# Full attention with side products in quarters, a scaled query and an early reciprocal

## The edit

- The side products of the loop are no longer given out by halves. Every step makes a quarter-unit piece (12 matmuls, four of the eight weight tiles) directly behind its scores, and every even step another one behind the turn. Their number is the same.
- ScalarE copies a finished half out between the two exponentials (every fourth step, at 2), behind the scaling (at 3) or behind the high part (at 0).
- The queries are multiplied by SCALE where their projection is copied out in the windowed attention. So the exponential has no scale and takes the negated maximum as its bias, and the 128 multiplications of that maximum (line 1465) are gone.
- The reciprocals of the two sums are two instructions; the first stands ahead of the second exponential's wait.
- ScalarE's scaling of the first map stands ahead of the high part of the values (step 2) and of the logarithm and root (step 4); before, it stood behind them.

```diff
@@ Side.out
-            def out(self, act, turn, k, half, unit, gate=False):
+            def out(self, act, turn, k, half, unit, gate=False, scale=1.0):
...
-                                     scale=0.5 if gate else 1.0).then_inc(q["side_out"], 1)
+                                     scale=0.5 if gate else scale).then_inc(q["side_out"], 1)
@@ attend_window, ScalarE
                     def side_out(n):
-                        side.out(act, 0, n // 2, n % 2, side_unit(n // 2))
+                        is_q = U_BQ <= side_unit(n // 2) < U_BK
+                        side.out(act, 0, n // 2, n % 2, side_unit(n // 2), scale=SCALE if is_q else 1.0)
@@ attend_full
                 FIRST, LAST = 3, 5
-                side_steps = [n for n in range(STEPS) if n % 2 == 0 or n % NT in (3, 5)]
-                assert FIRST + len(side_steps) + LAST == 2 * UNITS
-                half_of = {n: FIRST + i for i, n in enumerate(side_steps)}
+                QUARTERS = [(n, slot) for n in range(STEPS) for slot in ((0, 1) if n % 2 == 0 else (0,))]
+                assert FIRST + len(QUARTERS) // 2 + LAST == 2 * UNITS
+                part_of = {key: (FIRST + i // 2, i % 2) for i, key in enumerate(QUARTERS)}
@@ attend_full, TensorE
+                    def side_part(n, slot):
+                        half, second = part_of[n, slot]
+                        for c in range(4 * second, 4 * second + 4):
+                            side.part(pe, 0, half // 2, half % 2, c)
...
                         scores(n)
+                        side_part(n, 0)
                         if m == 2:
                             turn_values(h)
                         if m == 4 and h:
                             sum_squares(h - 1)
-                        if n in half_of:
-                            side_half(half_of[n])
                         if n:
                             turn(n - 1)
-                        if n % 2 and n >= 3:
+                        if n % 2 == 0:
+                            side_part(n, 1)
+                        elif n >= 3:
                             sum_values((n - 3) // 2)
@@ attend_full, ScalarE
                         for c in range(2):
-                            act.wait_ge(q["bias"], START + 2 * n + c + 1)
+                            act.wait_ge(q["negmax"], START + 2 * n + c + 1)
                             act.wait_ge(q["turned"], START + max(n - 1, 0))
-                            nc.scalar.activation(p[c][:], flat(pairs[c]), ACT.Exp, scale=SCALE, bias=st[:, 1, c:c + 1],
+                            nc.scalar.activation(p[c][:], flat(pairs[c]), ACT.Exp, bias=st[:, 0, c:c + 1],
                                                  accum_out=st[:, 2, c:c + 1]).then_inc(q["exped"], 1)
+                            if c == 0 and n % 4 == 2:
+                                side_out(part_of[n, 0][0])
+                        act.wait_ge(q["recip0"], START + n + 1)
+                        nc.scalar.activation(p[0][:], p[0][:], ACT.Copy, scale=st[:, 3, 0:1]).then_inc(q["scaled"], 1)
                         if m == 2:
                             high_values(h)
                         if m == 4 and h:
                             to_root(h - 1)
-                        act.wait_ge(q["recip"], START + n + 1)
-                        nc.scalar.activation(p[0][:], p[0][:], ACT.Copy, scale=st[:, 3, 0:1]).then_inc(q["scaled"], 1)
-                        if n in half_of:
-                            side_out(half_of[n])
+                        if n % 4 == 3:
+                            side_out(part_of[n, 0][0])
...
+                        if n % 4 == 0:
+                            side_out(part_of[n, 0][0])
@@ attend_full, VectorE
-                            dve.wait_ge(q["negmax"], START + 2 * n + c + 1)
-                            nc.vector.tensor_scalar(st[:, 1, c:c + 1], st[:, 0, c:c + 1], SCALE, None, ALU.mult)\
-                                .then_inc(q["bias"], 1)
+                        dve.wait_ge(q["exped"], START + 2 * n + 1)
+                        nc.vector.reciprocal(st[:, 3, 0:1], st[:, 2, 0:1]).then_inc(q["recip0"], 1)
...
                         dve.wait_ge(q["exped"], START + 2 * n + 2)
-                        nc.vector.reciprocal(st[:, 3, :], st[:, 2, :]).then_inc(q["recip"], 1)
-                        dve.wait_ge(q["recip"], START + n + 1)
+                        nc.vector.reciprocal(st[:, 3, 1:2], st[:, 2, 1:2]).then_inc(q["recip1"], 1)
+                        dve.wait_ge(q["recip1"], START + n + 1)
```

More of the change, by code:

```diff
@@ L143, in build_program @@
             "sined", "rotated", "hi", "lo", "v_in", "v_turned", "v_hi", "v_lo", "z_in", "tanh", "z_gate",
-            "scored", "negmax", "bias", "exped", "recip", "nlam", "scaled", "mixed", "turned", "a_hi", "a_lo",
-            "summed", "copied", "squared", "total", "log", "root", "normed", "gated", "stored"] + SIDE)
+            "scored", "negmax", "exped", "recip0", "recip1", "nlam", "scaled", "mixed", "turned", "a_hi",
+            "a_lo", "summed", "copied", "squared", "total", "log", "root", "normed", "gated", "stored"] + SIDE)
         AHEAD["prep"] = SIDE_AHEAD_IN
```

## The program it belongs to

```python
SEQ, D_MODEL, B_HEADS, B_QK_DIM, B_V_DIM = 1024, 1024, 4, 64, 128
proj = jnp.einsum('bsd,de->bse', rmsnorm(x, norm_g[l]), w_in[l])   # all branches, b_q, b_k, b_v, b_z among them
# full attention, four heads, two score maps (c = 0, 1) for each
q, k = apply_rope(q, cos, sin), apply_rope(k, cos, sin)
s = jnp.einsum('bqhcd,bkhcd->bhcqk', q, k) * B_QK_DIM ** -0.5
p = jax.nn.softmax(s, axis=-1)
a = p[:, :, 0] - lam * p[:, :, 1]
o = jnp.einsum('bhqk,bkhe->bqhe', a, v)
o = rmsnorm(o, sub_g) * (1.0 - lam_init)
y_b = jnp.einsum('bse,ed->bsd', o * jax.nn.silu(b_z), w_bo_b[l])
```

## Baseline

| | before |
|---|---|
| median of 3 runs | 3130.03 us (3124.94 to 3136.96) |
| profiled execution | 3130.03 us, span 3128.1 us |
| TensorE busy | 2750.6 us (88%) |
| VectorE busy | 1625.1 us (52%) |
| ScalarE busy | 1129.4 us (36%) |
| GpSimd busy | 1374.7 us (44%) |
| mean granted TensorE clock | 0.949 |
| exponentials of the full attention, line 1370 | 128, from 479.9 to 2328.6 us (64 for each layer) |

### Profiler output for the unedited kernel

How to read it: one execution, slowest core, us unless ns; L and a number is a source line. 1 busy time by engine, 2 the same in 40 slices (tenths; PEclk the granted TensorE clock), 3 DMA queues, 4 the chain that set the end, 5 groups by cost and what they waited for, 6 DMA issues and landing times. The chain is left out here.

```text
span 3128.1 us, 40207 instructions
## 1 busy us (share of the span) xinstructions
PE 2750.6 (88%) x15402; PEld 2252.0 (72%) x15402; DVE 1625.1 (52%) x1923; ACT 1129.4 (36%) x1862; POOL 1374.7 (44%) x1226
## 2 busy tenths in 40 slices
PE   6989988888889978899879999888898898798995
PEld 4868776777667768777667778676776777687774
DVE  5147536666567262475241665466655854334643
ACT  3024324566354313331111343255553551234211
POOL 4354334332379641155353632533324886203551
PEclk8999999999999989999989999999999999899997
DMA  5252233221345445653233422422213544456432
GB/s 182 82 143 88 88 96 96 80 86 57 115 144 180 135 126 157 200 189 118 76 130 101 136 95 68 130 82 81 68 61 118 189 158 128 143 154 243 128 114 74
DMA packets 393831, 378.42 MB, mean 121 GB/s; under 512 B 90528, under 2 KB 332832, under 8 KB 393632
## 3 DMA queue, kind: packets, MB, share of 16 engines
q1 hardware_dynamic: 356384, 293.97, 31.4%
q10 hardware_dynamic: 37248, 81.80, 7.0%
HBM read 247.70 MB, written 127.99 MB: 120 GB/s over the span
## 5 line engine op out<-in xcount | busy, mean ns | idle before, releaser
L263 PE MATMUL pair<-h_hi,w_hi 128*128 128x512 f32 x1792 | 738.9, 412 | 108.1 <-PEq L200 43.5
L243 POOL TENSOR_TENSOR w_hi<-w_stage,masks 128x256 fp32r<-128x256 f32 x432 | 414.0, 988 | 795.3 <-PE pair L263 643.0
L263 PE MATMUL pair<-h_lo,w_hi 128*128 128x512 f32 x1792 | 711.2, 397 | 0.0
L263 PE MATMUL pair<-h_hi,w_lo 128*128 128x512 f32 x1792 | 710.8, 397 | 0.0
L263 PEld LDWEIGHTS pair<-h_hi,w_hi 128*128 128x128 f32 x1792 | 345.5, 193 | 221.9 <-issue 90.6
L263 PEld LDWEIGHTS pair<-h_hi,w_lo 128*128 128x128 f32 x1792 | 344.0, 192 | 75.5
L263 PEld LDWEIGHTS pair<-h_lo,w_hi 128*128 128x128 f32 x1792 | 345.0, 193 | 72.5 <-issue 5.5
L248 POOL TENSOR_TENSOR w_lo<-w_stage,w_hi 128x256 fp32r<-128x256 f32 x432 | 350.7, 844 | 8.5
L278 ACT ACTIVATE ev<-pair 128x512 f32<-128x512 f32 x224 | 132.3, 591 | 536.4 <-PE pair L263 536.3
L214 PE MATMUL pair<-h_hi,w_hi 128*128 128x512 f32 x576 | 182.4, 398 | 45.2 <-DVE h_lo L590 24.8
L1370 ACT ACTIVATE diff_p<-pair,diff_stat 128x1024 f32<-128x1024 f32 x128 | 142.8, 1116 | 192.5 <-DVE diff_stat L1465 185.1
(11 more groups left out here) (281 smaller groups left out, 5031.6 us busy)
## 6 DMA issues: line engine op xcount, KB each, us to landing
w_stage<-in_w_in SPq DMA_DIRECT2D x132, 512.0 KB, 4.1
proj<-ev ACTq DMA_DIRECT2D x132, 512.0 KB, 2.7
gate<-proj SPq DMA_DIRECT2D x48, 512.0 KB, 3.5
prep_x<-proj SPq DMA_DIRECT2D x24, 512.0 KB, 3.4
resid<-xT SPq DMA_DIRECT2D x16, 512.0 KB, 8.6
diff_vx<-proj SPq DMA_DIRECT2D x16, 512.0 KB, 3.2
prep_g<-gc_rows SPq DMA_DIRECT2D x16, 512.0 KB, 5.5
qd_t<-prep_eg SPq DMA_DIRECT2D x16, 512.0 KB, 2.6
```

Source lines behind the costliest of these rows:

```text
L243: last = nc.gpsimd.tensor_tensor(w_hi[s][:, part], w_stage[s][:, part], bcast(ones, PIECE), ALU.mult)
L263: last = nc.tensor.matmul(bank(self.banks[half]), a[s][:, c, :], b[:, c, w], start=(c == 0 and n == 0), stop=(c == KC - 1 and n == 2))
```

## A guess before measuring

TensorE was taken as the busy engine, 68 of 80 us a head; +1.5 us per layer, +3 us for two, slightly more than returned by tighter reductions and a steadier clock, gave 3128 us, between 3096 and 3152.

## Timing with the edit

Slower: a run takes 0.95% more time than it did.

The kernel with the change takes 3156.82 us (median of 4 runs, 3156.65 to 3158.28) against 3128.26 us before (median of 4); ratio 1.0095, 95% interval [1.0079, 1.011]. It is 0.95% slower. The profiled execution took 3159.4 us, its span is 3157.5 us, the mean granted clock 0.942 against 0.949.

What follows compares the result with a forecast made beforehand.

Steps and rivals of the forecast that it cites:

- waits of about 6 us for the low part of the values: Step 2 of each head: TensorE ready 5.3 us into the step, low part of the values done at 11.4.
- about 7 us for the logarithm: Step 4: the turn waits for the logarithm, now behind the scaling with half the side work ahead; 1.7 us before.
- 16 us of idle time in a middle head: Each of the two middle heads: TensorE idle 16 us in place of 12, so +4 us a head.
- 3 us for the bank in step 6: Step 6: a wait of 3 us for the side products' bank, whose copy is behind a late exponential.
- the waits at the low part of the step before: Steps without a side product, and before the turn of the values (3.0 us a head): these waits are removed.
- The start of the loop: Start of each layer's loop: gains 2.5 us.
- a steadier clock may return a little: Whole kernel: tighter reductions and a steadier clock return a little more than the +3 us of two layers.
- slow side: Late reductions, exponentials and scalings add up: all eight heads take 4 us more, only the starts return 5 us; 3157 us.
- The first head: First head of a layer: has no root, so 2 us less.
- the last head at 2 us less: Last head of a layer: has no rotations, so 2 us less.
- The sum of 1.5 us a layer: Loop of each layer: 8 - 6.5 = +1.5 us, with two layers +3 us.
- The fast side: Waits for the values and the root stay near 3 us: 8 x 3 and 6 x 4 us return, about 3085 us.

## Afterwards

### Why the prediction missed

**The main cause of the outcome.** The change was predicted at no difference (2 us below the time before, at most 22 us above) and made the kernel 0.95% slower, 3156.8 us for 3128.3 us. The cause is the side work that no longer stands ahead of the turn in step 2 of each head and in step 4 of all but the first: TensorE pauses there for 5.3 to 5.6 us and for 6.2 us (3.4 us in the last head), and at each of these 14 pauses its granted clock fell to half. With only the second piece of these steps moved back ahead of the turn, and all the rest of the change kept, the kernel took 3109.4 us, 47 us less; with the side products in halves again, as before the change, it took 3116.6 us.

**What was right: where time would be lost.** The prediction expected waits of about 6 us for the low part of the values and about 7 us for the logarithm; the trace after shows 5.6 and 6.2 us in a middle head. It expected 16 us of idle time in a middle head where there had been 12; it is 14.4 against 11.8. It expected 3 us for the bank in step 6; that is 2.6 us. It expected the waits at the low part of the step before to go, and they are gone. The start of the loop, up to the first reduction of step 2, gained 2.6 us where 2.5 us were expected.

**The step that failed: the clock.** The prediction summed pauses only and said that "a steadier clock may return a little". The clock went the other way. In a middle head, idle time explains 2.6 of the 7 to 8 us more; the rest is busy time at a lower clock: 5.9 to 6.9 us of a head were lost to the clock after the change, 1.5 to 1.6 before. In both loops together the change cost 11.3 us of idle time and 16.7 us of clock. When 40 matmuls without a use were put into the two pauses, the turn behind them still waited, but the granted clock in the loop rose to 0.98 (0.91 with the change, in the first layer) and the kernel became 17 us faster, 3139.6 us. In its first loop the added work took 34.0 us, idle time fell by 32.2 us and the loss to the clock by 15.0 us. That shows the clock as a cost beside the idle time. The Trainium skill, "TensorE: Matmul & The Clock Gate", in the section "HAM oscillation — how this bites in real kernels", says of one kernel that each long gap of TensorE throttles it again, so that the work behind the gap starts at half rate. By that rule the sum would have had one more term on the slow side, and the traces here agree for the long pauses: granted clock 0.55 behind a pause of 5.6 us, and a stretch of half clock at each of the 14. Shorter pauses had such stretches as well. In the kernel before, of two pauses of 3.3 us in the same step of different heads, one had a granted clock of 1.00 around it and the other 0.53; its two loops have 11 such stretches, about 50 us, and those of the changed kernel 19, about 110 us.

**Luck in a number.** The prediction's slow side named 3157 us, which is the time measured, but by another way: late reductions and exponentials that add 4 us to every head. In the first layer the four heads took 0.8, 8.2, 7.1 and 0.4 us more, and in the middle heads 5.4 and 4.3 us of that are loss to the clock. That the numbers meet is chance.

**Mis-sized terms.** The first head was put at 2 us less, and took 0.8 us more (80.3 for 79.5 us); a middle head at 4 us more, and took 7 to 8; the last head at 2 us less, and took 0.4 us more (60.6 for 60.2 us, from its step 2 to the last subtraction). The sum of 1.5 us a layer came out at 14.6 and 11.4 us. These are the profile's lengths in the first layer, with clock and idle time together. Of 8.2 and 7.1 us in the middle heads 2.6 us each are idle time, where 4 us were expected; the rest of the miss is the clock. The first and last heads have the long wait for the values too (5.3 and 5.6 us), and the last one also one of 3.4 us for the logarithm.

**A gain that hid in the change.** Dropping the multiplication of the maximum and splitting the reciprocal was taken for a possible small return. Alone, on the kernel before, it gave 0.63% [0.39, 0.86], 3111.2 us, with 8 us less idle time in each loop. Two operations of 0.15 us a step are gone, and so are the waits of 0.23 us for the reciprocal, at 50 of the 64 scalings; which of the two gave how much was not measured. The quarters turned this into a loss: with the scaled query and ScalarE's order of before, halves took 3111 us and quarters 3138 us.

**ScalarE's new order** (scaling ahead of the high values and the root) lengthened both long waits by the 1.05 us of one pass. With quarters that cost 19 us; in the two loops of the profiled executions it was 13.8 us of idle time (the pauses' own 14 x 1.05 = 15 us) and 10.6 us of clock. With halves, where 24 matmuls filled the time, no cost could be told (0.9956 and 0.9937, intervals overlap).

**The fast side** that the prediction named, if the waits for values and root stayed short, was about 3085 us. With the piece moved ahead of the turn they were 1.4 and 2.5 us on average (3.4 us at most), and the kernel took 3109 us: part of the gain went into longer waits for the bank of the side products (15.9 us in the first layer, 9.0 with the change as it was). What a different place of ScalarE's bank copies would do to these was not tried.

### What to carry to other kernels

Independent work is worth most where a buffer has to be freed by other engines before the next write: spreading it evenly over the steps took it from the two places that needed it, and seven pieces a layer put back were worth 47 us. When waits are traded, compare the longest as well as the sum: in the loop of one layer 25 waits of at most 3.3 us (44 us) became seven of 3.4 to 6.2 us and seven of at most 2.6 us (48 us), and each of the seven long ones cost more than its own length through the clock of TensorE. Short pauses are not free of this: in the kernel before, the two loops lost 20 us to the clock at pauses of 2.2 to 3.3 us. A change of several parts should be timed part by part: here the scaled query with the split reciprocal gave 17 us, and the quarters took 27 us with ScalarE's old order and 40 us with its new one.

### What the runs showed of the hardware

- Around the end of a pause of 5.6 us TensorE's granted clock fell from 1.00 to 0.60 and 0.55 in windows of 4 us, and was back at 1.00 in the window that began 5.8 us after the first turn behind it; transposes took 1.94 us for eight instead of 1.03, side matmuls started 0.42 us apart instead of 0.23.
- The clock fell to half at each of 14 pauses of 3.4 to 6.2 us, and at 12 of the 15 pauses of 2.2 to 3.3 us in the kernel before. Of two pauses of 3.3 us in the same step of two heads, one had the clock at 1.00 around it, the other at 0.53.
- Work without a use, 5 us in each of 14 pauses, made the kernel 17 us faster: the stretches of half clock at these pauses were gone, and in the first loop the loss to the clock fell from 20.0 to 5.0 us.
